# The end of the last expert: where the inner rows are turned, how the columns are finished, when the norm's rows are loaded

**Profile.** How to read it: one execution, slowest core, us unless ns; L and a number is a source line. 1 busy time by engine, 2 the same in 40 slices (tenths; PEclk the granted TensorE clock), 3 DMA queues, 4 the chain that set the end, 5 groups by cost and what they waited for, 6 DMA issues and landing times.

```text
span 1739.2 us, 24691 instructions
## 1 busy us (share of the span) xinstructions
PE 1684.6 (97%) x9603; PEld 1467.3 (84%) x9603; DVE 1336.8 (77%) x1146; ACT 1033.8 (59%) x907; POOL 36.7 (2%) x73
## 2 busy tenths in 40 slices
PE   7999999999999999899999999999999999999995
PEld 7998989999989889788888888888888888888884
DVE  5856647444578565699998898898888998988984
ACT  5543444343345344377777677777677777776771
POOL 3000000000010000000000000000000000000000
PEclk9999999999999999999999999999999999999998
DMA  8534545655555235389999999999899999999982
GB/s 274 168 120 146 170 124 192 193 182 189 171 178 170 99 121 170 122 318 395 393 381 385 343 348 375 366 359 384 313 375 376 341 386 343 345 375 375 337 329 98
DMA packets 242653, 470.83 MB, mean 271 GB/s; under 512 B 9666, under 2 KB 85540, under 8 KB 242580
## 3 DMA queue, kind: packets, MB, share of 16 engines
q1 hardware_dynamic: 240244, 462.03, 74.5%
q0 software_dynamic: 2336, 7.78, 1.5%
HBM read 468.60 MB, written 1.06 MB: 270 GB/s over the span
## 4 chain that ended last, share of the span: by engine, by line
PE 93%; DVE 3%; ACT 2%; DMA 1%; issue 1%; POOL 0%; DVEq 0%; SPq 0%
PE PS L852 16%; PE PS L853 16%; PE PS L854 16%; PE PS L1324 12%; PE PS L1325 12%; PE PS L1329 12%; PE PS L848 2%; PE PS L1309 1%; DMA RAW<-in_w_in_dram 1%; PE PS L1166 1%; PE PS L1115 1%; PE PS L1367 1%; PE PS L1154 1%; DVE SPL L1844 1%; ACT SPH L1537 1%
## 5 line engine op out<-in xcount | busy, mean ns | idle before, releaser
L1844 DVE TENSOR_TENSOR SPL<-RAW,SPH 128x2048 fp32r<-128x2048 f32 (+2 forms) x105 | 233.9, 2230 | 164.7 <-ACT SPH L1537 164.3
L1324 PE MATMUL PS<-SPH,XGH 128*128 128x512 f32 x672 | 267.0, 397 | 0.0
L1325 PE MATMUL PS<-SPL,XGH 128*128 128x512 f32 x672 | 262.2, 390 | 0.0
L1537 ACT ACTIVATE SPH<-RAW 128x2048 fp32r<-128x2048 f32 (+2 forms) x105 | 195.5, 1863 | 94.5 <-PE PS L854 81.7
L852 PE MATMUL PS<-XTH,SPH 128*128 128x256 f32 x816 | 232.5, 285 | 4.5 <-ACT QK L1603 1.8
L853 PE MATMUL PS<-XTL,SPH 128*128 128x256 f32 x816 | 231.5, 284 | 0.0
L854 PE MATMUL PS<-XTH,SPL 128*128 128x256 f32 x816 | 231.5, 284 | 0.0
L1329 PE MATMUL PS<-SPH,XGL 128*128 128x512 f32 x672 | 180.1, 390 | 0.0
L852 PEld LDWEIGHTS PS<-XTH,SPH 128*128 128x128 f32 x816 | 157.2, 193 | 6.8 <-issue 2.1
L853 PEld LDWEIGHTS PS<-XTL,SPH 128*128 128x128 f32 x816 | 157.3, 193 | 0.4
L854 PEld LDWEIGHTS PS<-XTH,SPL 128*128 128x128 f32 x816 | 157.2, 193 | 0.0
(11 more groups left out here) (291 smaller groups left out, 3543.4 us busy)
## 6 DMA issues: line engine op xcount, KB each, us to landing
R1a_flat<-in_moe_w_dram SPq DMA_DIRECT2D x56, 1024.0 KB, 7.3
R1b_flat<-in_moe_w_dram SPq DMA_DIRECT2D x56, 1024.0 KB, 7.4
R3a_flat<-in_moe_w_dram SPq DMA_DIRECT2D x56, 1024.0 KB, 6.9
R3b<-in_moe_w_dram SPq DMA_DIRECT2D x56, 1024.0 KB, 7.4
R2a<-in_moe_w_dram SPq DMA_DIRECT2D x56, 1024.0 KB, 7.4
R2b<-in_moe_w_dram SPq DMA_DIRECT2D x56, 1024.0 KB, 7.6
RAW<-in_ffn_w_dram SPq DMA_DIRECT2D x33, 1024.0 KB, 5.3
RAW<-in_w_in_dram SPq DMA_DIRECT2D x28, 1024.0 KB, 5.4
```

The lines of the kernel that those rows point to most:

```text
L1324: mm(dst, XGH[:, t, s], WH[:, i, :], start=(t == 0), stop=False)
L1325: mm(dst, XGH[:, t, s], WL[:, i, :], start=False, stop=False)
L1537: return a.activation(dst, src, ACT.Copy)
L1844: return v.tensor_tensor(dst, src, hi, ALU.subtract)
```

**Old kernel.**

| of the kernel before | us |
|---|---|
| median of three runs | 1740.32 |
| profiled execution | 1741.3 |
| its span | 1739.2 |
| TensorE busy | 1684.6 (97%) |
| VectorE busy | 1336.8 (77%) |
| ScalarE busy | 1033.8 (59%) |
| one matmul of the last down products, start to end | 0.39 to 0.40 |
| last low half of a w2 block "a", VectorE | 1706.13 to 1708.42 |
| `HTH` (ScalarE) and `HTL` (VectorE) of the last step | 0.60 and 0.69 |
| loads of `GB` for the last norm, issue to landing | 4.6 and 5.3 |
| last low half of a w2 block "b" ready, PE starts it | 1716.22, 1716.28 |

**Task.**

```python
def _moe(h, router, w1, w3, w2):
    ...
    gate_full = jnp.sum(jax.nn.one_hot(top_idx, N_EXPERTS, dtype=jnp.float32) * gates[..., None], axis=1)
    out = jnp.zeros_like(t)
    for e in range(N_EXPERTS):
        out = out + gate_full[:, e:e + 1].astype(t.dtype) * _swiglu(t, w1[e], w3[e], w2[e])
    return out.reshape(b, s_len, d)
...
        h = _layer_norm(ALPHA * h + f, ln3_g[l], ln3_b[l])
```

**Patch.** The last expert's last step gets its transposes between blocks "a" and "b" of the step before, and tiles of its own for the turned rows (`LASTH`, `LASTL`). ScalarE splits block "b" ahead of the turned rows. The last down products run through all four inner blocks for the first half of the columns, then for the second half, and signal each half. The scatter products use four different banks. The last norm's rows are loaded by the queue of SyncE once the last read of `S2al` is over; before, GpSimd's queue loaded them after the sums.

```diff
+        LASTH, LASTL = [over(f"LAST{x}", [P, FE], F32R, f"XT{x}")[:] for x in "HL"]
...
+        LAST_BANKS = (3, 5, 7, 2)
...
+            after(sp, w2_used["a"], N_EXPERTS * STEPS - 1)
             extra_experts(sp, extra_weights, full_experts(sp))
+            for i, rows in enumerate((ln3_g, ln3_b)):
+                sp.dma_start(GB[:, i, :], rows[DEPTH - 1].partition_broadcast(P)).then_inc(last_rows, 16)
...
+                def last_down(k, n):
+
+                    after(pe, turned_done, k + 1)
+                    for half in range(2):
+                        q = slice(half * HALF, (half + 1) * HALF)
+                        for c in "ab":
+                            if half == 0:
+                                after(pe, lo2[c], k + 1)
+                            WH, WL = by_rows(S1H[c]), by_rows(S1L[c])
+                            for f in range(2):
+                                r = slice((f if c == "a" else 2 + f) * P, (f + 1 if c == "a" else 3 + f) * P)
+                                last = mm3(PS[:, half, :], LASTH[:, r], LASTL[:, r], WH[:, f, q], WL[:, f, q],
+                                           False, c == "b" and f == 1)
+                        last.then_inc(w2_used["ab"[half]], 1)
...
-                    if i == 3:
+                    if i == 3 and not last_step:
                         after(pe, scatter_done, n * 4 + 1)
...
                         down("a", k - 1, n, False, False)
+                        if final:
+                            turn_hidden(k)
                         down("b", k - 1, n, False, False)
...
-                    turn_hidden(k)
-                    down("a", k, n, False, True, True)
-                    down("b", k, n, False, True, True)
+                    last_down(n * STEPS + (STEPS - 1), n)
...
-                    if half == 0:
+                    if last_step:
+                        after(act, w2_used["ab"[half]], n * STEPS + STEPS)
+                    elif half == 0:
                         after(act, w2_used["b"], n * STEPS + STEPS)
...
                     split2("a", k, True)
-                    take_turned(k)
                     split2("b", k, True)
-                    take_half(n, 0)
+                    take_turned(k, True)
+                    take_half(n, 0, True)
                     take_half(n, 1, True)
...
-                dve.sem_inc(experts_added, 1)
                 for b in range(TB):
                     statistics(o, N, b, layer)
-                gb_loaded.wait(dve, layer, 3)
+                dve.wait_ge(last_rows, 32)
```

More of the change, by code:

```diff
@@ L531, in hybrid_encoder @@
         one_done = sem("one_done")
-        experts_added = sem("experts_added")
+        last_rows = sem("last_rows")
         gather_ready = sem("gather_ready")
@@ L556, in hybrid_encoder, with scatter_bank @@
         SCATTER_BANKS = (3, 5, 7, 3)
+        LAST_BANKS = (3, 5, 7, 2)
+        def scatter_bank(i, last_step):
+            return PS[:, (LAST_BANKS if last_step else SCATTER_BANKS)[i], :]
         def full_experts(eng):
@@ L743, in extra_weights @@
                 expert_weights(e, n, False)
+                after(sp, w2_used["a"], (n + 1) * STEPS - 1)
             sp.wait_ge(tile_ready, TILE_NO["OX3", 1] + 1)
@@ L828, in _ @@
                 for i, (gg, bb) in enumerate(lns):
-                    if layer == DEPTH - 1 and i == 2:
-                        pool.wait_ge(experts_added, 1)
-                    else:
+                    if layer < DEPTH - 1 or i < 2:
                         resid_done.wait(pool, layer, i)
-                    pool.dma_start(GB[:, 0, :], gg[layer].partition_broadcast(P)).then_inc(gb_loaded.sem, 16)
-                    pool.dma_start(GB[:, 1, :], bb[layer].partition_broadcast(P)).then_inc(gb_loaded.sem, 16)
+                        pool.dma_start(GB[:, 0, :], gg[layer].partition_broadcast(P)).then_inc(gb_loaded.sem, 16)
+                        pool.dma_start(GB[:, 1, :], bb[layer].partition_broadcast(P)).then_inc(gb_loaded.sem, 16)
                     if i == 0:
@@ L1337, in turn_hidden, with down @@
                     last.then_inc(turned_ready, 1)
-                def down(c, k, n, first, final, last_step=False, earlier=True):
+                def last_down(k, n):
[11 more added lines that the diff above has]
+                        last.then_inc(w2_used["ab"[half]], 1)
+                def down(c, k, n, first, final, earlier=True):
                     after(pe, lo2[c], k + 1)
@@ L1345, in down @@
                             pe.wait_ge(y_lo, n * 2)
-                    WH, WL = (S1H, S1L) if last_step else (S2H, S2L)
-                    WH, WL = by_rows(WH[c]), by_rows(WL[c])
+                    WH, WL = by_rows(S2H[c]), by_rows(S2L[c])
                     for f in range(2):
@@ L1363, in scatter @@
                         pe.wait_ge(onet_done, m + 1)
-                    if i == 3:
+                    if i == 3 and not last_step:
                         after(pe, scatter_done, n * 4 + 1)
                     for k, part in enumerate(y_parts(half, last_step)):
-                        last = mm(PS[:, SCATTER_BANKS[i], :], ONET[:, x, b, :], part, start=(k == 0), stop=(k == 1))
+                        last = mm(scatter_bank(i, last_step), ONET[:, x, b, :], part, start=(k == 0), stop=(k == 1))
                     last.then_inc(scatter_ready, 1)
@@ L1378, in turn_ones, with expert @@
                     last.then_inc(onet_ready, 1)
-                def expert(n, m, x, earlier, next_gather=None, besides=None):
+                def expert(n, m, x, earlier, next_gather=None, besides=None, final=False):
                     k0 = n * STEPS
@@ L1413, in expert, with later @@
                     down("b", k - 1, n, True, False)
-                    def later(k, gather_of=None):
+                    def later(k, gather_of=None, final=False):
                         up("a", 0, k, x)
@@ L1432, in expert @@
                         besides()
-                    later(k0 + (STEPS - 1), next_gather)
+                    later(k0 + (STEPS - 1), next_gather, final)
                 def conclude(n, m, x):
-                    k = n * STEPS + (STEPS - 1)
-                    turn_hidden(k)
-                    down("a", k, n, False, True, True)
-                    down("b", k, n, False, True, True)
+                    last_down(n * STEPS + (STEPS - 1), n)
                     for i in range(4):
@@ L1445, in pair @@
                     expert(p * PAIR, p, 0, not first)
-                    expert(p * PAIR + 1, p, 1, True, None if final else p + 1, besides)
+                    expert(p * PAIR + 1, p, 1, True, None if final else p + 1, besides, final)
                 gather(0, 0, 0)
@@ L1463, in extra @@
                     gather(m, 1, n * STEPS, P)
-                    expert(n, m, 0, False)
+                    expert(n, m, 0, False, final=True)
                     conclude(n, m, 0)
@@ L1741, in silu, with take_turned @@
                     a.activation(SIL, PS[:, 2, :], ACT.Silu).then_inc(silu_done, 1)
-                def take_turned(k):
+                def take_turned(k, last_step=False):
                     after(act, turned_ready, k + 1)
-                    after(act, w2_used["b"], k)
-                    high(HTH, PS[:, 6, :]).then_inc(turned_hi, 1)
+                    if not last_step:
+                        after(act, w2_used["b"], k)
+                    high(LASTH if last_step else HTH, PS[:, 6, :]).then_inc(turned_hi, 1)
                 def period(k, earlier=True, ahead=True, rows_of=None):
@@ L2337, in hidden, with take_turned, add_rows @@
                     v.tensor_tensor(HID, SIL, PS[:, 4, :], ALU.mult).then_inc(hidden_done, 1)
-                def take_turned(k):
+                def take_turned(k, last_step=False):
                     dve.wait_ge(turned_hi, k + 1)
-                    low(HTL, PS[:, 6, :], HTH).then_inc(turned_done, 1)
-                def add_rows(e, n, i):
+                    hi, lo = (LASTH, LASTL) if last_step else (HTH, HTL)
+                    low(lo, PS[:, 6, :], hi).then_inc(turned_done, 1)
+                def add_rows(e, n, i, last_step=False):
                     half, b = i // 2, i % 2
@@ L2348, in add_rows @@
                     dve.wait_ge(scatter_ready, n * 4 + (i + 1))
-                    v.scalar_tensor_tensor(out=z, in0=PS[:, SCATTER_BANKS[i], :], scalar=pick(gate, e, b), in1=z,
+                    v.scalar_tensor_tensor(out=z, in0=scatter_bank(i, last_step), scalar=pick(gate, e, b), in1=z,
                                            op0=ALU.mult, op1=ALU.add).then_inc(scatter_done, 1)
@@ L2395, in conclude @@
                     split2("a", k, True)
-                    take_turned(k)
+                    take_turned(k, True)
                     split2("b", k, True)
-                    take_half(n, 0)
+                    take_half(n, 0, True)
                     take_half(n, 1, True)
                     for i in range(4):
```

(2 more changed lines are left out.)

**Forecast.** With nothing overlapping at the end, one chain from turned inner rows through products, sums and norm to the store bounds the span. Sums 3.1 us sooner plus 2.35 at the norm gave 5.45 us (0.31%): 1734.9 us, range 1733.8 to 1736.4.

**Effect.** New time over old: 0.9962, so close to no change.

Over 18 runs each, the changed kernel took 1735.26 us (median) and the kernel before 1740.88 us: 5.62 us or 0.32% less by the medians; the ratio of the runs is 0.9962 with a 95% interval of 0.9948 to 0.9976, which is 4.2 to 9.1 us. Single runs of one kernel spread by more than that (before 1738.85 to 1748.2, after 1733.17 to 1741.43), so a microsecond more or less is read from the traces here, not from the times. The spread goes with TensorE's granted clock, taken as the mean of an execution: at 0.993 the changed kernel took 1733.26 to 1733.87 us and the kernel before, in 19 runs taken beside the experiments, 1738.96 to 1741.3 us; at 0.987 and 0.988 they took 1739.72 to 1741.43 and 1746.08 to 1748.27 us, so at the same clock the runs of the two kernels don't overlap.

What follows compares the result with a forecast made beforehand.

Steps and rivals of the forecast that it cites:

- within 0.3%: Whole kernel: time stays within 0.3% of the kernel before; chance 0.40, beside 0.58 for faster by over 0.3%.
- Products without a gap: Last down products: with transposes 12 products earlier, 24 products run from 1711.30 without a gap, ending 1717.0 instead of 1719.3.
- The close margin: Before the last products' second block: VectorE's second low half ends near 1712.4, just ahead of first use at 1712.7.
- The halves: Between products and sums: only one copy (0.60) and one subtraction (0.69) remain; sums start 3.1 us sooner.
- The load: Last norm's rows: issued near 1709 to 1712, there about 8 us early, giving 2.35 us more.
- Additivity: End of the kernel: 3.1 us up to the sums and 2.35 us at the norm add to 5.45 us.
- The feared side: End of the kernel: rows' load hits last expert's transfers or turned rows come late; costs 6 us, 1746 us; chance 0.02.
- The other fear: Last down products: turned rows come late, so the products stall by the old 1.5 us and more.

**Why the prediction was right, and where it was off.**

The measured cause: at the end of the kernel, where nothing follows to overlap with, each engine waits for the one before. The change took three waits out (TensorE's 1.50 us for the turned rows and 0.31 us for the low half of the second inner block, VectorE's 2.44 us for the norm's rows) and put the split of the result's first half beside products of the second. In the traces, from the first down product of the second-last step ("the mark") to the end, the kernel before took 33.87 us and the changed one 27.87. Undoing one piece at a time in the changed kernel cost 2.59 us for the early transposes, 0.97 us for the column halves and 2.43 us for the early load, together 5.99 of the 6.00 us, with spans known to 0.1 us.

- **Forecast of the time.** 1734.9 us was forecast, with 1733.8 to 1736.4 as the range, by a saving of 5.45 us or 0.31%. Measured were 1735.26 us, 5.62 us less than the 1740.88 us of the kernel before by the medians (0.32%), and a ratio of 0.9962 with an interval of 0.9948 to 0.9976. The forecast gave "within 0.3%" 0.40 beside 0.58 for "faster"; the interval reaches to both sides of that bound, so the caution was right. That the two savings lie within 0.2 us of each other is partly luck, since single runs of one kernel spread over 8 to 9 us. The traces, counted from the mark, show 6.00 us, 0.55 more than forecast: 0.18 up to the sums, 0.28 from there to the norm, and 0.09 behind the norm's start.
- **Products without a gap.** The forecast said that the four transposes, set 12 products earlier, would let the 24 last products run on, and that these would end 2.3 us sooner. In the trace the last of them started 13.57 us after the mark before (1718.90 - 1705.33) and 11.20 us after it now (1714.83 - 1703.63): 2.37 us. The first of the 24 was put at 1711.30, a start that was not worked out; it came 5.98 us after the mark, which is 1711.31 on the scale of the kernel before. With the transposes alone put back, the tensor engine waited 1.41 us for the turned rows and 0.54 us for the second block's low half, and the span ended 2.59 us later.
- **The close margin.** The low half of the second inner block's weights was forecast 0.3 us ahead of its first use. It was 0.39 us ahead. Had VectorE been half a microsecond later there, a wait would have come back.
- **The halves.** The forecast had one copy and one subtraction left between the products and the sums, and the sums 3.1 us sooner. They started 3.28 us sooner (16.14 us after the mark before, 12.86 now). With the products finished block by block again and all else as changed, the sums came 0.90 us and the end 0.97 us later.
- **The load.** The forecast had the rows issued between 1709 and 1712, landed some 8 us early, and the norm 2.35 us sooner on top of the sums. They were issued at 1710.13 and 1710.53 and landed 7.7 us early. With this load as the only change the kernel took 1738.32 us against 1741.3 us for the kernel before beside it, ratio 0.998 (0.9963 to 0.9998), and its span ended 2.70 us sooner after the mark. The term that was mis-sized is this one: it was put at 2.35 because "the operation still needs its own start". It needed none. The norm's first operation started at 1723.36, 0.08 us before the row of the statistics in front of it ends, so all of the 2.44 us of waiting went and 0.08 more. Another 0.11 us went with the signal that VectorE had raised to start the old load: the idle time between the sums and the statistics fell from 0.73 to 0.62 us, and it was 0.73 us again in the changed kernel with the load and its signal put back. 2.44 + 0.08 + 0.11 gives 2.63 us, which is what the norm's start gained with the load as the only change (25.64 to 23.01 us after the mark).
- **Additivity.** The forecast added the two parts without saying what would show that they don't overlap. The load alone gave 2.70 us, the products alone 3.57 us, the whole 6.00 us. The 0.27 us too much are nearly the difference in the load's own length: where it stayed behind the sums it landed after 5.26 us in one trace (kernel before) and 4.94 in the other (products changed alone), and the wait for it was 2.44 and 2.12 us. One trace each doesn't show whether that is chance.
- **The feared side.** That the load would run into the last weights' transfers didn't happen. The last of those was issued at 1696.79 and had landed by 1701.77, where ScalarE starts on it; the load was issued 8.4 us after that. The other fear was turned rows that come late. The forecast said that several us of margin would have to vanish for either; this margin was smaller. The turned rows were split at 1708.37, 1.24 us ahead of the first product that reads them, and the second block's low half had its 0.39 us; both held.
- **Not settled.** How much of the 2.43 to 2.70 us comes from the earlier issue and how much from SyncE's queue wasn't tried by itself. The second load took 4.7 to 5.1 us from issue to landing on SyncE's queue and 4.9 to 5.3 us on GpSimd's, so the queue could have given some tenths of a microsecond if the issue had stayed late, and the earlier issue the rest. ScalarE's new order, which splits the second weight block ahead of the turned rows, wasn't undone by itself either, so the 2.59 us belong to the early transposes with this order in place. An estimate of what the old order would cost: in the kernel before, the block's split started 0.49 us after that of the turned rows, and VectorE's low half 1.94 us after that; with the turned rows split from 1707.06 on, the low half would run from 1709.49 for 2.29 us and be 0.8 us late for its use at 1710.97. The fourth scatter bank shows no gain: the four sums took 2.73 us with three banks and 2.72 with four.

The Trainium skill says in "DMA: Bandwidth & Descriptors", section "SWDGE vs HWDGE vs iDMA", that descriptors made in hardware, for DMAs issued from SyncE or ScalarE, have the faster setup. The traces agree in direction: the first of the two loads landed after 3.3 to 3.6 us from SyncE's queue and after 4.0 and 4.6 us from GpSimd's, though at different points of the ending. For this kernel that didn't matter once the rows were 7.7 us early.

**What to carry to other kernels.**

Look at the last stretch, where nothing follows to overlap with, as a chain of its own: 6.0 us of a 33.9 us ending went here without a faster instruction, by moving a small step of one engine (four transposes) ahead of work that its successors don't need, by finishing one half of a result while the other half is computed, and by issuing a load when its buffer comes free and not when its reader comes near. Before adding such gains up, take each one's start from the row that will then end last; a whole wait can vanish, and the signals that served it go too. When single runs spread by more than the gain, count from a row ahead of the change in each trace, and compare runs at the same granted clock: here one fall of the clock near 490 us, in the trace of the kernel before and not in that of the changed one, moved everything behind it by 1.5 us.

**What the runs showed of the hardware.**

A tiny GpSimd operation took three times as long beside a VectorE operation. The power that makes `rstd` (128x1) took 0.54 us in the kernel before, when VectorE was waiting for the rows, and 1.52 us in the changed one, when the norm's first operation ran beside it. The instructions that write `rstd` (count, shortest/median/longest in ns, first and last start), in the kernel before with only the load moved ahead:

```profile
L820 POOL TENSOR_TENSOR rstd<-var,mhalf x2: 539/1028/1516, 1725.2 to 1727.0; 128x1 f32<-128x1 f32 x2
```

The same in the changed kernel with the load put back behind the sums:

```profile
L821 POOL TENSOR_TENSOR rstd<-var,mhalf x2: 543/551/559, 1721.0 to 1722.7; 128x1 f32<-128x1 f32 x2
```

Where VectorE's norm starts at once, the second of the two is the long one, with 1.52 us; where VectorE waits for the rows, both are short. In the changed kernel it ran from 1723.52 to 1725.04, and VectorE's first operation of 1.28 us from 1723.36 to 1724.64. The statistics of VectorE beside the first `rstd` didn't stretch it (0.54 us). It cost nothing, as its result is needed only for the second row block, at 1727.1.

The Trainium skill says in "SBUF — State Buffer", section "Who interferes with whom", that a VectorE instruction with two inputs in SBUF contends with a GpSimd instruction that reads SBUF, and that one with at most one such input, outside its two-port modes, doesn't. The traces fit: the norm's operation reads `N` and `GB`, the statistics read `N` alone. The GpSimd operation ended 0.40 us after the VectorE operation that it ran into; that the shared port is the reason wasn't tried by itself.
